# Eight experts' tokens gathered at once, from two float32r parts of x, in a decoder trunk's mixture of experts

## The chip, the cores and the metric

The kernel runs on one core of one Trainium2 chip. The time is what the device takes for one execution of the whole program, in microseconds. Before the change three runs gave 1404.0, 1407.16 and 1408.4 us (median 1407.16).

## What is computed

The reference is two decoder layers over 256 tokens of width 1024. Each layer runs four token mixers side by side behind one input projection, then a mixture of 64 experts of which each token takes 8, and one shared expert. All arrays are float32. The part that the change touches is the routed half of the mixture:

```
scores = sigmoid(x @ router_w)                  # 256 x 64
top_e  = the 8 experts of each token, by groups
g      = scores[top_e] / sum * 2.5
for each expert e, over its tokens t:
    h = silu(x[t] @ w_gate[e]) * (x[t] @ w_up[e])     # 1024 -> 256
    y[t] += g[t, e] * (h @ w_down[e])                 # 256 -> 1024
```

## The kernel before

Tokens stand on the partitions in two tiles of 128 (NT = 2), the width 1024 is worked as KD = 8 blocks k of 128. A channel d is d = 8 q + k, so block k of x is a view with a stride of eight elements.

**The expert stage** of a layer takes the 64 experts in 32 pairs. For each pair `pair(j, b)` on TensorE does, in this order: the gate and up products of both experts out of `wgu[b]` (L924, 32 matmuls, the two experts in the two column halves of the array); the first half of the scatter of the pair before; the transposes of the gated hidden rows (L941); the second half of the scatter (L881), a product of the transposed map `SelT` with the rows `Y2`, which stand as two float32r parts; the transposed map and gates of the next pair (L889, L891); and the down products (L961). Two pairs make one step of the loop, j over 16, b over 0 and 1. The weights of a pair are 6 MB (6.29 million bytes) in float32. They come over one queue of SyncE, two buffers deep: the buffers of gate and up are asked for again in halves h as soon as L924 has read each half (`gu_used`), the buffer of the down weights when L961 has read it (`dn_used`). SyncE issues strictly in this order: gate and up half 0, half 1, down, next pair.

**The gather** brings the tokens of an expert together: a 0/1 matrix `Sel` (token x slot, CAP = 64 slots an expert) is multiplied from the left by x, which gives `XG`, the gathered rows already transposed. x is split into three bfloat16 parts `X3`, so a block k of four experts takes 3 parts x 2 token tiles = 6 matmuls of 256 columns (L864). One gather serves two pairs (four experts): in the loop it is done in the pair with b = 1, blocks 0 to 3 between the gate/up products and the hidden transposes, blocks 4 to 7 after the first scatter half. Each bank of 512 columns holds two blocks; ScalarE copies bank 1 to `XG` (L991), VectorE bank 2 (L1673). `Sel` itself is made by VectorE (`selection`, L1249 with a 128x512 result), one selection for each four experts. The opening of the stage gathers the first two experts ahead of pair 0 and the next two in pair 0, in 48 matmuls of 128 columns each.

The split: ScalarE rounds x to the first part, VectorE subtracts, ScalarE rounds the rest, VectorE subtracts again, for two token tiles.

The loop's lines are written once and run by registers on every engine; each engine goes through its own list in order and waits on semaphores.

Of the kernel before, what the change touches and what calls it, by code (L numbers as in the profile page):

```python
# [19 lines left out]
P = 128  # L20
# [10 lines left out]
QUADS = EXPERTS // 4  # L31
# [40 lines left out]
for _name, _n in (("ident", P), ("before", P), ("ones", T), ("causal", SCORE), ("att_add", SCORE),  # L72
# [8 lines left out]
    norm2_loaded rms_in rms_out sel_ready selg_ready rank_next gathered xg_act xg_dve silu_done h_done ht_tr  # L81
# [4 lines left out]
def hybrid_kernel(nc, x_in, w_in, cols_in, rows_in, cst_in, w_out, router_w, e_gate, e_up, e_down,  # L86
                  sh_gate, sh_up, sh_down, out, debug=None, layers=DEPTH):
    with ExitStack() as ctx:
        def sb(name, n, dt=F32):
            return ctx.enter_context(nc.sbuf_tensor(name, [P, n], dt))  # L90
# [17 lines left out]
        last_pair2 = sb("last_pair2", 1, I32)  # L108
# [93 lines left out]
        def mscr16(*dims):  # L202

            n = 1
            for d in dims:
# [18 lines left out]
        some_sel = Sel.rearrange("p t e s -> p (t e s)")  # L224
        filler = view(misc, 0, 320).bitcast(BF16)

        X3 = [stage[:, 2048 + D * i:2048 + D * (i + 1)].bitcast(BF16).rearrange("p (t d) -> p t d", t=NT)
              for i in range(3)]
# [142 lines left out]
        x_rest = msem("x_rest")  # L371
        x_mid = msem("x_mid")
# [14 lines left out]
        def _(sp):  # L387
# [30 lines left out]
            for l in range(layers):  # L418
# [43 lines left out]
                last = sp.value_load(last_pair2[0:1, 0:1], min_val=PAIRS // 2 - 1, max_val=ROUNDS * PAIRS // 2 - 1)  # L462
                pairs2 = last + 1
                sp.sem_inc(in_experts, 1)
                with sp.Fori(0, last) as j:
                    for b in range(2):
                        load_gate_up(l, base, j + 1, b)
                        load_down(j + 1, b)
                sp.wait_ge(dn_used[1], base + last + 2)
                sp.sem_inc(sp_held, 1)  # L470

                if l + 1 < layers:
                    for gi in range(2):
                        load_in(l + 1, gi)
                    sp.reg_add(before_dp, before_dp, pairs2)
# [17 lines left out]
        def _(pe):  # L493
# [185 lines left out]
            for l in range(layers):  # L679
# [34 lines left out]
                if l:  # L714
                    keep_busy(ident16, some_sel, 4)
                else:
                    keep_busy(filler[:, 0:P], filler[:, P:5 * P], 8)
# [137 lines left out]

                xs = [x.rearrange("p t (q k) -> p t k q", k=KD) for x in X3]
# [28 lines left out]
                def transposed_map(j, b):  # L885

                    pe.wait_ge(S.selg_ready, j + 1)
                    for t in range(NT):
                        pe.transpose(selT_ps[:, t * P:(t + 1) * P], Sel[:, t, 2 * b:2 * b + 2, :], ident16)  # L889
                    for t in range(NT):  # L890
                        mm = pe.matmul(gate_ps, Sel[:, t, 2 * b:2 * b + 2, :], Gp[:, t, 2 * b:2 * b + 2, :],  # L891
# [4 lines left out]
                last = pe.value_load(last_pair2[0:1, 0:1], min_val=PAIRS // 2 - 1, max_val=ROUNDS * PAIRS // 2 - 1)  # L896
                pairs2 = last + 1
# [5 lines left out]
                gather(0, KD, 0, 2)  # L903
# [3 lines left out]
                def pair(j, b, first=False, final=False, opening=False):  # L907

                    g = 2 * j + b

                    if opening:
                        pe.wait_ge(S.xg_act, b + 1)
                        pe.wait_ge(S.xg_dve, b + 1)
                    else:
# [940 lines left out]
```

## Time and profile before

| | us |
|---|---|
| median of three runs | 1407.16 (1404.0 to 1408.4) |
| the profiled execution | 1405.24 |
| its span, first to last instruction | 1403.0 |
| TensorE busy | 1372.9 |
| VectorE busy | 606.4 |
| ScalarE busy | 288.6 |

The profiled execution lies 1.9 us under the median; 2.2 us of it are outside the span. The expert stages run from 196 to 693 us and from 889 to 1386 us of the span; in the forty slices of the profile they are the two stretches in which the DMA engines move some 400 GB/s. 2048 matmuls of L924 are 64 pairs of 32, so each layer goes through its experts once.

### The profile page before, as it was taken

The numbers are of one execution on the slowest core, as the hardware profiler recorded it, in microseconds if no ns is written. First come the engines' busy times: TensorE is split into PE (matmuls) and PEld (weight loads), VectorE is DVE, ScalarE is ACT, GpSimd is POOL, SyncE is SP. The second block draws the span as 40 slices with busy tenths as digits, with TensorE's granted clock in tenths as the row PEclk, the third lists the DMA queues.
The fourth block names the chain that finished last, engine by engine and source line by source line (L and its number), as shares of the span: only waits on it lengthen the run. The fifth ranks groups of instructions, "written<-read, shape, count | busy, mean of one in ns | idle before, by whom it ended". The sixth has DMA issues, their size and how long they took to land.

```text
span 1403.0 us, 20290 instructions
## 1 busy us (share of the span) xinstructions
PE 1372.9 (98%) x7317; PEld 720.9 (51%) x7318; DVE 606.4 (43%) x1383; ACT 288.6 (21%) x556; POOL 0.2 (0%) x4
## 2 busy tenths in 40 slices
PE   8999999999999999999999999999999999999995
PEld 7646544455444444554476455455444444554442
DVE  2455653334333433334454557334333433343335
ACT  3233211111111111111242332111111111111111
POOL 0000000000000000000000000000000000000000
PEclk9999999999999999999999999999999999999998
DMA  6733749999999999999455327699999999999991
GB/s 238 277 120 121 307 155 371 402 402 401 403 393 402 400 400 401 401 404 402 182 206 227 121 109 270 235 383 404 397 397 403 399 398 403 398 403 403 395 393 52
DMA packets 94996, 455.25 MB, mean 324 GB/s; under 512 B 6128, under 2 KB 6512, under 8 KB 75376
## 3 DMA queue, kind: packets, MB, share of 16 engines
q1 hardware_dynamic: 94960, 454.76, 82.3%
q8 instruction: 23, 0.38, 0.1%
q14 instruction: 13, 0.11, 0.0%
HBM read 453.69 MB, written 1.05 MB: 324 GB/s over the span
## 4 chain that ended last, share of the span: by engine, by line
PE 94%; DVE 3%; ACT 1%; DMA 1%; issue 1%; SPq 0%; DVEq 0%
PE ps L924 31%; PE ps L864 13%; PE ps L961 9%; PE psA L961 8%; PE psA L881 7%; PE ps L746 6%; PE ps L742 4%; PE psA L787 4%; PE ps L881 2%; PE psA L808 2%; PE psA L941 2%; PE ps L706 2%; DMA stage<-in_w_in 1%; PE psA L889 1%; PE psA L816 1%
## 5 line engine op out<-in xcount | busy, mean ns | idle before, releaser
L924 PE MATMUL ps<-wbuf,misc 128*64 128x512 f32 x2048 | 450.4, 592 | 0.0
L924 PEld LDWEIGHTS ps<-wbuf,misc 128*64 128x64 f32 x2048 | 147.2, 137 | 292.5 <-issue 292.5
L1709 DVE SCALAR_TENSOR_TENSOR misc<-misc,ps 128x256 f32<-128x256 f32 x64 | 30.8, 481 | 385.8 <-ACT misc L1203 385.8
L864 PEld LDWEIGHTS ps<-misc,stage 128*128 128x128 bf16 x1632 | 168.8, 145 | 35.5 <-issue 34.6
L864 PE MATMUL ps<-misc,stage 128*128 128x256 bf16 (+1 forms) x1632 | 183.1, 269 | 0.1
L1249 DVE TENSOR_TENSOR ACC<-ACC,psA 128x512 f32<-128x512 f32 x192 | 125.7, 682 | 5.2 <-PE psA L881 3.2
L961 PE MATMUL ps<-wbuf,misc 128*64 128x512 f32 x512 | 124.0, 605 | 0.0
L961 PE MATMUL psA<-wbuf,misc 128*64 128x512 f32 x512 | 120.7, 592 | 0.0
L881 PE MATMUL psA<-Y,SelT 128*128 128x512 f32 x384 | 116.0, 410 | 0.0
L746 PE MATMUL ps<-stage,XT 128*128 128x512 f32 x256 | 114.5, 602 | 0.0
L1203 ACT ACTIVATE misc<-ps 128x256 f32<-128x256 f32 x64 | 24.6, 385 | 410.9 <-PE ps L924 410.9
L1673 DVE COPY misc<-ps 128x512 f32<-128x512 f32 x64 | 44.2, 691 | 115.2 <-PE ps L864 115.2
L881 PEld LDWEIGHTS psA<-Y,SelT 128*128 128x128 f32 x384 | 67.4, 189 | 39.1 <-issue 27.6
L991 ACT ACTIVATE Y<-ps 128x512 fp32r<-128x512 f32 x64 | 38.2, 597 | 200.9 <-PE ps L961 200.9
L746 PEld LDWEIGHTS ps<-stage,XT 128*128 128x128 f32 x256 | 48.2, 193 | 56.6 <-issue 55.6
L961 PEld LDWEIGHTS psA<-wbuf,misc 128*64 128x64 f32 x512 | 36.8, 137 | 73.0 <-issue 73.0
L1249 DVE TENSOR_TENSOR Y<-psA,Y 128x512 fp32r<-128x512 f32 x64 | 44.2, 691 | 61.7 <-ACT Y L991 61.7
L1249 DVE TENSOR_TENSOR Y<-ps,Y 128x512 fp32r<-128x512 f32 x64 | 44.2, 691 | 52.4 <-ACT Y L991 52.4
L991 ACT ACTIVATE misc<-ps 128x512 f32<-128x512 f32 x64 | 38.3, 599 | 100.4 <-PE ps L864 100.4
L742 PE MATMUL ps<-XT,stage 128*128 128x256 f32 x256 | 57.2, 382 | 0.0
L787 PE MATMUL psA<-stage,XT 128*128 128x512 f32 x128 | 56.4, 593 | 0.0
L742 PEld LDWEIGHTS ps<-XT,stage 128*128 128x128 f32 x256 | 48.0, 190 | 8.2 <-issue 2.0
(275 smaller groups left out, 1038.2 us busy)
## 6 DMA issues: line engine op xcount, KB each, us to landing
wbuf<-in_exp_w_gate SPq DMA_DIRECT2D x128, 1024.0 KB, 10.5
wbuf<-in_exp_w_up SPq DMA_DIRECT2D x128, 1024.0 KB, 15.9
wbuf<-in_exp_w_down SPq DMA_DIRECT2D x64, 2048.0 KB, 13.7
stage<-in_w_in SPq DMA_DIRECT2D x12, 2048.0 KB, 7.7
stage<-in_w_out SPq DMA_DIRECT2D x8, 1024.0 KB, 6.7
rowp<-in_rows SPq DMA_DIRECT2D x4, 1024.0 KB, 6.6
stage<-in_w_in SPq DMA_DIRECT2D x2, 1024.0 KB, 4.8
wbuf<-in_sh_w_gate SPq DMA_DIRECT2D x2, 1024.0 KB, 4.8
```

What stands on the lines that cost most here:

```text
L706: mm = pe.matmul(ps[u][:, m * T + t * P:m * T + (t + 1) * P], w[:, k, m * P:(m + 1) * P], XT3[:, k, t * P:(t + 1) * P], start=(k == 0), st ...
L742: mm = pe.matmul(bank[:, m * T:(m + 1) * T], w[:, k, c:c + P], XT3[:, k, :], start=(k == 0), stop=(k == KD - 1))
L746: mm = pe.matmul(bank, XT3[:, k, h * P:(h + 1) * P], w[:, k, :], start=(k == 0), stop=(k == KD - 1))
L787: mm = pe.matmul(ps[4 + 2 * t + n], XT3[:, k, t * P:(t + 1) * P], wo[:, k, n * 512:(n + 1) * 512], start=(i == 0 and k == 2 * m), stop=(i ...
L864: mm = pe.matmul(ps[1 + at // 512][:, at % 512:at % 512 + n], xs[i // NT][:, i % NT, k, :], Sel[:, i % NT, e0:e0 + es, :], start=(i == 0), ...
L881: mm = pe.matmul(ps[SCATTER_BANK[q]], SelT[1 - b][:, t * P:(t + 1) * P], Y2[:, i, n * 512:(n + 1) * 512], start=(i == 0), stop=(i == 1))
L924: mm = pe.matmul(ps[0][64 * e:64 * e + CAP, :], XG[:, k, CAP * (2 * b + e):CAP * (2 * b + e + 1)], wgu[b][:, e, :, k, :], start=(k == 0), ...
L961: mm = pe.matmul(ps[3 + n][64 * e:64 * e + CAP, :], HT[:, k, CAP * e:CAP * (e + 1)], wdn[b][:, e, k, n * 512:(n + 1) * 512], start=(k == 0 ...
L991: return act.activation(o, i, ACT.Copy)
L1249: return dve.tensor_tensor(o, a, b, op)
L1673: dve.tensor_copy(XG[:, k, CAP * e.start:CAP * e.stop], ps[2].rearrange("p (k s) -> p k s", k=k.stop - k.start)).then_inc(S.xg_dve, 1)
L1709: dve.scalar_tensor_tensor(Hh, HS, gslot, ps[0][:, F:2 * F], ALU.mult, ALU.mult)\
```

## The change

The loop's unit is now four pairs (an octet o, eight experts), and everything of the gather goes by octets.

- x is split into two float32r parts `X2`, written in the order of the channel blocks, so that block k is contiguous: one rounding copy on ScalarE and one subtraction on VectorE for each token tile, where there were two of each.
- `selection(o)` makes the 0/1 matrix of eight experts twice: `SelR` in float32r for the gather, and `Sel` in bfloat16 for the transposed maps, each with a result of 128x1024.
- `gather(o, ks)` takes 2 parts x 2 token tiles = 4 matmuls of 512 columns for a block k. A block now fills a bank. The two banks alternate, so from k = 2 on TensorE waits for the copy of block k - 2.
- In the loop the gather of the next octet stands in the fourth pair (p = 3), blocks 0 to 3 and 4 to 7 where the two halves stood. The other three pairs have none. The opening gathers all eight experts ahead of pair 0.
- `XG` is eight tiles of 128x512, four of them in the memory of `XT`.

SyncE issues the same loads of the same sizes in the same order.

```diff
-        Sel = mscr16(NT, 4, CAP)
-        Gp = mscr16(NT, 4, 4)
+        Sel = view(stage, 7168, NT * 4 * CAP).bitcast(BF16).rearrange("p (t e s) -> p t e s", t=NT, e=8)
+        Gp = mscr16(NT, 8, 4)
-        XG = mscr(KD, 4 * CAP)
+        XG = [*(mscr(8 * CAP) for _ in range(4)), *(view(XT, 8 * CAP * i, 8 * CAP) for i in range(4))]
...
+        X2r = sb_over("stage", 2048, "X2", 2 * NT * D, F32R)
+        X2 = [X2r[:, NT * D * i:NT * D * (i + 1)].rearrange("p (t k q) -> p t k q", t=NT, k=KD) for i in range(2)]
+        Xk = Xv.rearrange("p t (q k) -> p t k q", k=KD)
+        SelR = sb_over("misc", 4608, "SelR", NT * 8 * CAP, F32R)[:, :].rearrange("p (t e s) -> p t e s", t=NT, e=8)
...
-                def gather(k0, ks, e0, es):
-
-                    n = es * CAP
-                    for k in range(k0, k0 + ks):
-                        at = (k - k0) * n
-                        for i in range(3 * NT):
-                            mm = pe.matmul(ps[1 + at // 512][:, at % 512:at % 512 + n], xs[i // NT][:, i % NT, k, :],
-                                           Sel[:, i % NT, e0:e0 + es, :], start=(i == 0), stop=(i == 3 * NT - 1))
-                        if (at + n) % 512 == 0:
-                            mm.then_inc(S.gathered, 1)
+                def gather(o, ks):
+
+                    for k in ks:
+                        if k >= 2:
+                            pe.wait_ge((S.xg_act, S.xg_dve)[k % 2], 4 * o + k // 2)
+                        for i in range(2 * NT):
+                            mm = pe.matmul(ps[1 + k % 2], X2[i // NT][:, i % NT, k, :], SelR[:, i % NT],
+                                           start=(i == 0), stop=(i == 2 * NT - 1))
+                        mm.then_inc(S.gathered, 1)
...
-                    split = b == 0 or final
-                    if first:
-                        gather(0, KD, 2, 2)
-                    elif split:
+                    ahead = p == 3 and not final
+                    if ahead:
+                        pe.wait_ge(S.sel_ready, o + 2)
+                        gather(o + 1, range(KD // 2))
+                    elif not first:
                         scatter(g, b, g + 2, halves=(0,))
-                    else:
-                        pe.wait_ge(S.sel_ready, j + 2)
-                        gather(0, KD // 2, 0, 4)
...
-                    tt(Sel, slot, over(mine, CAP), ALU.is_equal).then_inc(S.sel_ready, 1)
-                    dve.tensor_copy(Gp, Gs[:, :, bass.ds(e0, 4), :]).then_inc(S.selg_ready, 1)
+                    tt(SelR, slot, over(mine, CAP), ALU.is_equal).then_inc(S.sel_ready, 1)
+                    tt(Sel, slot, over(mine, CAP), ALU.is_equal).then_inc(S.sel16_ready, 1)
+                    dve.tensor_copy(Gp, Gs[:, :, bass.ds(e0, 8), :]).then_inc(S.selg_ready, 1)
...
-                gathered_bank(2, slice(4, 8), slice(0, 2))
+                for k in range(1, KD, 2):
+                    gathered_bank(0, k)
```

TensorE at the opening of a layer's expert stage, ahead of the first gate/up product. Before:

```order
L864 MATMUL ps1<-misc,stage 128x128 [waits sel_ready0]
L864 MATMUL ps1<-misc,stage 128x128 x23
L864 MATMUL ps2<-misc,stage 128x128 x24
L889 MATMUL psA<-misc 128x128 [waits selg_ready0]
```

The same place now:

```order
L873 MATMUL ps1<-SelR_50,X2_49 128x512 [waits sel_ready0]
L873 MATMUL ps1<-SelR_50,X2_49 128x512 x3
L873 MATMUL ps2<-SelR_50,X2_49 128x512 x4
L873 MATMUL ps1<-SelR_50,X2_49 128x512 [waits xg_act0]
L873 MATMUL ps1<-SelR_50,X2_49 128x512 x3
L873 MATMUL ps2<-SelR_50,X2_49 128x512 [waits xg_dve0]
L873 MATMUL ps2<-SelR_50,X2_49 128x512 x3
```

48 matmuls of 128 columns for two experts have become 32 of 512 columns for eight (four more blocks follow in the same way), and from the third block on each waits for a copy of ScalarE (`xg_act`) or VectorE (`xg_dve`).

VectorE at the same opening; SelR and stage (the new place of Sel) are the two 0/1 matrices, L1694 and L1691 the sums that start `ACC`. Before:

```order
L1249 TENSOR_TENSOR misc<-cst,misc 128x512
L1657 COPY misc<-misc 128x32
L1659 TENSOR_SCALAR misc<-misc 128x2x4 [waits sel_ready0]
L1694 SCALAR_TENSOR_TENSOR ACC<-X,psA 128x512 [waits sho_done,x_split,rank_next0]
L1694 SCALAR_TENSOR_TENSOR ACC<-X,psA 128x512 [waits sho_done] x2
L1673 COPY misc<-ps2 128x4x128 [waits gathered0]
```

Now:

```order
L1251 TENSOR_TENSOR SelR_50<-cst,misc 128x1024
L1251 TENSOR_TENSOR stage<-cst,misc 128x1024
L1654 COPY misc<-misc 128x64
L1657 TENSOR_SCALAR misc<-misc 128x2x8 [waits sel16_ready0,sel_ready0]
L1691 SCALAR_TENSOR_TENSOR ACC<-X,psA 128x512 [waits sho_done,x_split,rank_next0]
L1691 SCALAR_TENSOR_TENSOR ACC<-X,psA 128x512 [waits sho_done] x2
L1671 COPY misc<-ps2 128x512 [waits gathered0] x2
L1671 COPY XT<-ps2 128x512 [waits gathered0] x2
```

The three sums stand ahead of the copies out of bank 2 as they did, but TensorE's fourth block now waits for the first of these copies.

TensorE in the loop, from the end of the gate/up products of the pair that gathers. Before (b = 1, every second pair):

```order
L924 MATMUL ps0<-wbuf,misc 64x512 [waits gu_loaded11]
L924 MATMUL ps0<-wbuf,misc 64x512 x7
L864 MATMUL ps1<-misc,stage 128x256 [waits sel_ready0]
L864 MATMUL ps1<-misc,stage 128x256 x11
L864 MATMUL ps2<-misc,stage 128x256 x12
L941 MATMUL psA<-cst,misc 128x128 [waits st_done0,ht_done0,h_done0]
```

Now (p = 3, every fourth pair):

```order
L930 MATMUL ps0<-wbuf,XT 64x512 [waits gu_loaded11]
L930 MATMUL ps0<-wbuf,XT 64x512 x7
L936 REGISTER_ALU
L873 MATMUL ps1<-SelR_50,X2_49 128x512 [waits sel_ready0]
L873 MATMUL ps1<-SelR_50,X2_49 128x512 x3
L873 MATMUL ps2<-SelR_50,X2_49 128x512 x4
L871 ISA
L873 MATMUL ps1<-SelR_50,X2_49 128x512 [waits xg_act0]
L873 MATMUL ps1<-SelR_50,X2_49 128x512 x3
L873 MATMUL ps2<-SelR_50,X2_49 128x512 [waits xg_dve0]
L873 MATMUL ps2<-SelR_50,X2_49 128x512 x3
L941 REGISTER_ALU
```

## Rows read from the trace of the kernel before

**Rows 1.** The page: busy time, and the DMA engines' rate in forty slices.

```profile
PE 1372.9 (98%) x7317; PEld 720.9 (51%) x7318; DVE 606.4 (43%) x1383; ACT 288.6 (21%) x556; POOL 0.2 (0%) x4
...
GB/s 238 277 120 121 307 155 371 402 402 401 403 393 402 400 400 401 401 404 402 182 206 227 121 109 270 235 383 404 397 397 403 399 398 403 398 403 403 395 393 52
```

**Rows 2.** Timeline (start, length, what): three successive gate/up products on TensorE.

```profile
510.41 7.04 PE L924 MATMUL ps<-wbuf,misc 128*64 128x512 f32 x32
...
523.52 7.04 PE L924 MATMUL ps<-wbuf,misc 128*64 128x512 f32 x32
...
541.69 7.04 PE L924 MATMUL ps<-wbuf,misc 128*64 128x512 f32 x32
```

**Rows 3.** Chain that ended last, 600 to 660 us: half a gather, half a scatter.

```profile
624.42 2.77 PE ps L864 x24
...
627.42 0.93 PE psA L881 x4
628.35 2.68 PE ps L864 x24
```

**Rows 4.** Up-weight loads (L412) issued in 230 to 270, and in 590 to 630 us.

```profile
DMA to landing us min/median/max: 11.1/13.2/14.9
...
DMA to landing us min/median/max: 17.2/19.1/21.0
```

**Rows 5.** The same, issued in 930 to 970 and in 1290 to 1330 us.

```profile
DMA to landing us min/median/max: 11.4/13.2/14.9
...
DMA to landing us min/median/max: 16.8/18.7/21.2
```

**Rows 6.** Layer one: first up load of the stage, last one, and its product.

```profile
200.41 0.42 SPq L412 DMA_DIRECT2D wbuf<-in_exp_w_up  x1
...
DMA to landing us min/median/max: 8.9/8.9/8.9
...
656.67 2.13 SPq L412 DMA_DIRECT2D wbuf<-in_exp_w_up  x1
...
DMA to landing us min/median/max: 20.9/20.9/20.9
...
679.95 7.04 PE L924 MATMUL ps<-wbuf,misc 128*64 128x512 f32 x32
```

**Rows 7.** Layer two: the same five.

```profile
893.31 0.42 SPq L412 DMA_DIRECT2D wbuf<-in_exp_w_up  x1
...
DMA to landing us min/median/max: 9.1/9.1/9.1
...
1349.99 2.25 SPq L412 DMA_DIRECT2D wbuf<-in_exp_w_up  x1
...
DMA to landing us min/median/max: 20.5/20.5/20.5
...
1372.80 7.04 PE L924 MATMUL ps<-wbuf,misc 128*64 128x512 f32 x32
```

**Rows 8.** Timeline of the opening of the expert stage, layer one.

```profile
190.16 0.69 DVE L1249 TENSOR_TENSOR misc<-cst,misc 128x512 bf16<-128x512 f32 x1 [1.25 <-issue]
...
190.91 3.16 PE L864 MATMUL ps<-misc,stage 128*128 128x128 bf16 x48
191.09 1.88 DVE L1694 SCALAR_TENSOR_TENSOR ACC<-X,psA 128x512 f32<-128x512 f32 x3
...
195.96 7.09 PE L924 MATMUL ps<-wbuf,misc 128*64 128x512 f32 x32
```

**Rows 9.** The same of layer two, where TensorE came to the gather later.

```profile
881.38 0.69 DVE L1249 TENSOR_TENSOR misc<-cst,misc 128x512 bf16<-128x512 f32 x1 [1.00 <-DVE misc L1249]
...
883.82 3.13 PE L864 MATMUL ps<-misc,stage 128*128 128x128 bf16 x48
```

**Rows 10.** The page's groups: a float32 product, and a copy out of PSUM.

```profile
L746 PE MATMUL ps<-stage,XT 128*128 128x512 f32 x256 | 114.5, 602 | 0.0
...
L1673 DVE COPY misc<-ps 128x512 f32<-128x512 f32 x64 | 44.2, 691 | 115.2 <-PE ps L864 115.2
```

More of the change, by code:

```diff
@@ L30 @@
 PAIRS = EXPERTS // 2
-QUADS = EXPERTS // 4
+OCTETS = EXPERTS // 8
 TOP_K = 8
@@ L943, in pair @@
                     mm.then_inc(S.ht_tr, 1)
-                    if not split:
+                    if ahead:
                         scatter(g, b, g + 2, halves=(0,))
-                        pe.wait_ge(S.xg_act, 2 * j + 3)
-                        pe.wait_ge(S.xg_dve, 2 * j + 3)
-                        gather(KD // 2, KD // 2, 0, 4)
+                        gather(o + 1, range(KD // 2, KD))
                     if not first:
@@ L966, in _ @@
                 pe.sem_inc(in_experts, 1)
-                pair(0, 0, first=True, opening=True)
-                pair(0, 1, opening=True)
-                with pe.Fori(1, last) as j:
-                    for b in range(2):
-                        pair(j, b)
-                pair(last, 0)
-                pair(last, 1, final=True)
-                scatter(2 * pairs2, 0, 2 * pairs2 + 1)
+                for p in range(4):
+                    pair(0, p, opening=True)
+                with pe.Fori(1, last) as o:
+                    for p in range(4):
+                        pair(o, p)
+                for p in range(4):
+                    pair(last, p, final=True)
+                scatter(4 * octets, 0, 4 * octets + 1)
                 if l + 1 < layers:
-                    keep_busy(ident16, some_sel, 16)
-                pe.reg_add(before_dp, before_dp, pairs2)
+                    keep_busy(ident16, some_ones, 16)
+                pe.reg_add(before_dp, before_dp, 2 * octets)
         @block.scalar
@@ L1218, in pair @@
                         else:
-                            act.wait_ge(dn_used[b], base + j + 2)
+                            act.wait_ge(dn_used[b], use)
                         copy(Y2[:, 0, s], ps[3 + n]).then_inc(S.ys_hi, 1)
                 act.sem_inc(in_experts, 1)
-                pair(0, 0, first=True)
-                pair(0, 1)
-                with act.Fori(1, last) as j:
-                    for b in range(2):
-                        pair(j, b)
-                pair(last, 0)
-                pair(last, 1, final=True)
+                for p in range(4):
+                    pair(0, p, opening=True)
+                with act.Fori(1, last) as o:
+                    for p in range(4):
+                        pair(o, p)
+                for p in range(4):
+                    pair(last, p, final=True)
                 act.activation(spare, ones[:, 0:1], ACT.Sqrt)
@@ L1699, in _, with pair @@
                     start_sum(q)
-                gathered_bank(2, slice(4, 8), slice(0, 2))
+                for k in range(1, KD, 2):
+                    gathered_bank(0, k)
                 map_columns(0, 0)
                 start_sum(3)
-                def pair(j, b, first=False, final=False, ahead=True):
-                    g = 2 * j + b
+                def pair(o, p, opening=False, final=False):
+                    g, b = 4 * o + p, p % 2
                     dve.wait_ge(S.silu_done, g + 1)
@@ L1728, in _ @@
                 dve.sem_inc(in_experts, 1)
-                pair(0, 0, first=True)
-                pair(0, 1)
-                with dve.Fori(1, last) as j:
-                    for b in range(2):
-                        pair(j, b)
-                pair(last, 0, ahead=False)
-                pair(last, 1, final=True, ahead=False)
-                dve.wait_ge(S.acc_done, 8 * pairs2 + ACC0 - 4)
+                for p in range(4):
+                    pair(0, p, opening=True)
+                with dve.Fori(1, last) as o:
+                    for p in range(4):
+                        pair(o, p)
+                for p in range(4):
+                    pair(last, p, final=True)
+                dve.wait_ge(S.acc_done, 16 * octets + ACC0 - 4)
                 dve.wait_ge(S.norm2_loaded, 16)
```

178 lines of the change are left out of this document (87 added, 91 removed).

## The prediction, made before the change was run

> **What bounds the kernel now.** I read the page's busy times first, then the DMA rate by slices. TensorE is busy for 1372.9 of 1403.0 us and looks like the only bound; but in the two expert stages the DMA engines run at 400 GB/s and do not fall off it [rows 1]. So two resources are near their end, and the next question is which has slack.
>
> TensorE's pace comes from the starts of the gate/up products [rows 2]: 523.52 - 510.41 = 13.11 us for a pair without a gather, 541.69 - 523.52 = 18.17 us for one with it, 31.28 us for two, 15.64 us a pair. On the chain that ended last it is TensorE from one to the next [rows 3].
>
> The weights' pace is in the time from issue to landing of the up loads. If the queue kept up, it would be constant. It grows: the median is 13.2 us at 250 us and 19.1 us at 610 us [rows 4], 5.9 us in 360 us, which are 23.0 pairs: 0.257 us a pair. In layer two it is 18.7 - 13.2 = 5.5 us in the same stretch [rows 5], 0.239 us a pair. The slowest part of the DMA stream therefore needs 15.64 + 0.25 = **15.89 us a pair**, more than TensorE. It is already the slower one; it only started with slack, which it spends. The reader is to see this in the landing times alone: no wait for a load shows up anywhere before.
>
> What slack is left at the end: the last up load of layer one was issued at 656.67 and landed 20.9 us later, at 677.6; it holds blocks 4 to 7, which pair 31 reads from half way through its product, 679.95 + 3.43 = 683.4 (a little under half of its 7.04 us). Slack 5.8 us [rows 6]. In layer two 1349.99 + 20.5 = 1370.5 against 1372.80 + 3.43 = 1376.2: 5.7 us [rows 7]. **A faster TensorE can take these 5.8 and 5.7 us, and no more, unless the stream itself starts earlier or runs faster.**
>
> **The change, part by part.**
>
> *The gather in the loop.* Before, a gather is 24 + 24 matmuls in 2.77 + 2.68 = 5.45 us [rows 3], 0.1135 us for 256 columns; two in four pairs are 10.9 us. The new matmul has float32r operands on both sides and 512 columns: the nearest row is the scatter, of that very kind, 4 in 0.93 us [rows 3], 0.233 us. 32 of them are 7.4 us in four pairs. The other end is the float32 product, 114.5 / 256 = 0.447 us [rows 10]; I take 0.233, since the scatter's operands are of the same type. What a gather adds to a pair is less than its length, since it covers about 0.4 us of waiting for the hidden rows: before 18.17 - 13.11 = 5.06 us, twice 10.1; now 7.4 - 0.4 = 7.0 us, once. The new waits for the copies: a block takes TensorE 0.93 us, the copy of the other bank 0.69 us on VectorE [rows 10] and some 0.2 us of signals, so it is tight; between 0 and 0.3 us for each of six waits, I take 0.3 us in all. Behind such a wait stand the hidden transposes and the scatter. Four pairs then cost TensorE 62.56 - 10.1 + 7.3 = 59.8 us, **14.94 us a pair**, 0.7 us less than before and 0.95 us less than the weights need.
>
> *What the weights allow.* At 15.89 against 14.94 us TensorE uses up the slack about 0.95 us a pair, and from the middle of the layer waits for loads at some gate/up products of pairs 0 to 2 of an octet (13.1 us of work against 15.89 us of stream). All that was gained is given back there.
>
> *The opening.* Now TensorE gathers eight experts before pair 0. VectorE's 0/1 matrix took 0.69 us for 512 columns [rows 8]; 1024 take between 1.2 and 1.4, so the gather starts 0.6 us later, at 191.5. Blocks 0 to 2 run to 194.3. Block 3 needs VectorE to have copied block 1, and VectorE first makes the second matrix (1.25), the gate copy and rank step (0.35) and three sums (1.88) [rows 8]: from 191.4 to 194.9, plus the copy 0.69, 195.6. Five more blocks at 0.93 end at 200.3. Before, the gather ended at 190.91 + 3.16 = 194.1. The rest up to the product at 195.96 is unchanged: **+6.3 us**, with a little for waits 6.5. In layer two TensorE comes to the gather only at 883.82, so that VectorE's longer selection is covered [rows 9]: 32 x 0.233 = 7.4, against 3.13, and about 0.6 us for the three sums that still stand before the first copy: **+4.9 us**. Nothing else is late there, as the sums' inputs are ready. The first up load is issued behind half of product 0, so the stream starts later by the same amounts; this is the price that counts.
>
> *What the stream gets back.* From the landing of the first up load, 200.41 + 8.9 = 209.3, to the last, 677.6, it took 468.3 us [rows 6]. Between them lie 29 pairs and one third, 88 thirds of 15.89 / 3 = 5.297 us, 466.1 us. The 2.2 us are early idleness while TensorE was gathering in its first two pairs. Now these have no gather, and the stream isn't starved. Layer two: 1370.5 - 902.4 = 468.1 us [rows 7], so 2.0 us.
>
> *The sum.* Layer one: the last up load lands at 209.3 + 6.5 + 466.1 = 681.9, its half product could start 683.4 before: -1.5 us. Layer two: 902.4 + 4.9 + 466.1 = 1373.4 against 1376.2: -2.8 us. Together **-4.3 us**. Pair 31's down weights land 5.3 us later and are wanted 6.1 us later, so they hold nothing up.
>
> *Edits at no cost.* The split of x loses two ScalarE copies and two VectorE subtractions for each layer; they lay beside shared products on TensorE, so nothing is gained. The selection in the loop (two wide results in place of one) puts some 1.8 us (2 x 1.25 - 0.69) ahead of VectorE's second-part rows of that pair; the scatter that reads them comes after the next gate/up product, 6.9 us on. If that cover were gone it would cost 1.8 us in each octet. SyncE's list is the same loads in the same order.
>
> **A page beside it.** The landing times show that one part of the stream falls behind while the rate over all engines stays at 400 GB/s [rows 1, 4]. The Trainium skill, page "DMA: Bandwidth & Descriptors", section "iDMA fabric — 4 AXI ports for 8 engines, asymmetric across TPBs", says that a bulk load runs at the pace of its slowest engine, and gives 408.7 GB/s for a load stream alone. By that figure, an estimate: 6.29 MB in 15.4 us a pair, some 15 us less for each layer than by the rows, and a time of about 1371 us.
>
> **The rivals.**
>
> *The stream can go faster than 15.89.* It was never asked to: TensorE's pace set the demand, and the slow part may be slowed by the others. Then TensorE bounds all of it. Before, 15 gathers of 5.06 us and one in pair 0 that cost between 0 and 3.2 (I take 2): 77.9 us; now 7 of 7.3, 51.1 us: -26.8 us a layer, with the opening -20.3 and -21.9, together -42: 1363 us. Against it: the slow part was behind from the start and its backlog only grew, so it never rested. Part of this is likelier than all: each 0.1 us a pair faster gives 2.9 us a layer.
>
> *The stream is the bound and turns out slower.* The two layers differ by 0.02 us a pair already. Its place is the waits of gate/up products for `gu_loaded`. Each 0.1 us a pair costs 2 x 2.9 us once TensorE no longer covers it: the change loses from 15.89 + 0.07 = 15.96 us on. At 16.15 the sum is -4.3 + 15.2 = +11 us: 1417 us. The kernel before would not feel such a pace, since it ends with 5.8 us of slack; that makes this a one-sided risk. A longer opening works the same way, us for us.
>
> *The gather runs at the float32 pace.* 32 x 0.447 = 14.3 us: four pairs take 66.7 us of TensorE, 16.7 a pair, now above the stream. The opening costs 6.9 us more. Per layer 13.4 - 7 (first two pairs) + 7 x 4.1 = +35, together +70: 1475 us. That would also be the case in which the change doesn't do what it says. Against it: the scatter's row.
>
> **How the numbers follow.** The four executions on record (1404.0, 1405.24, 1407.16, 1408.4) have their middle at 1406.2; the sum stands against the profiled one, 1405.24 - 4.3 = 1400.9, and from that middle 1401.9. I predict **1402 us**. A measurement tells about 0.3%, 4.2 us, so the likeliest case lies on the border. Chances: stream-bound at 15.8 to 16.0 us a pair 0.66 (1395 to 1409; faster 0.30, same 0.28, slower 0.08); faster stream 0.18 (1363 to 1395); slower stream or opening 0.13 (slower 0.11, same 0.02); float32 pace 0.03. Together faster 0.48, same 0.30, slower 0.22. The range 1388 to 1412 leaves out about half of the faster stream and half of the slower one.
>
> **What would show each step.** Product starts 13.1 us apart for pairs 0 to 2 and about 20.4 for p = 3 in the first half of a layer; later an octet of 63.5 us with waits for loads, about 2.7 us at one of its products. A gather matmul of 0.233 us. The first gate/up product at 202.5 and, from the start of its layer, 4.9 us late in the second. Slack of the last up load zero. Landing times that stop growing once TensorE waits. Wrong if an octet takes 60 us to the end (the stream had more), if it takes over 64 (less), or if a gather matmul is above 0.3 us.

## The result and the profile after

| | before | after |
|---|---|---|
| median of 4 executions each | 1406.02 us (1404.0 to 1408.4) | **1364.16 us** (1362.23 to 1365.41) |
| profiled execution, and its span | 1405.24 us, 1403.0 us | 1364.28 us, 1362.4 us |

The ratio is **0.971, 95% interval 0.9687 to 0.9732**: 2.9% faster. The forecast was 1402 us with a range of 1388 to 1412. The result lies outside it, at the fast end of the first rival (1363 us). The prediction gave 0.18 to all of that rival, from 1363 to 1395 us.

The page of the kernel after: busy times, rate in forty slices, and the groups of the second half of the gate/up product and of the gather.

```profile
PE 1327.6 (97%) x6198; PEld 646.1 (47%) x6198; DVE 616.5 (45%) x1347; ACT 288.6 (21%) x552; POOL 0.2 (0%) x4
...
GB/s 230 301 124 124 273 106 357 412 413 413 415 412 413 413 415 413 413 413 414 305 198 251 116 72 314 129 403 414 413 413 413 414 415 413 413 414 415 413 413 144
...
L930 PE MATMUL ps<-wbuf,XT 128*64 128x512 f32 x1024 | 230.7, 592 | 0.9 <-DMA wbuf<-in_exp_w_up 0.8
...
L873 PE MATMUL ps<-SelR,X 128*128 128x512 f32 x512 | 129.7, 405 | 1.5 <-DVE misc L1671 0.9
```

TensorE is busy 45 us less than before [rows 1]. The DMA engines moved 412 to 415 GB/s in nearly every slice of the expert stages, where before it was about 400. The same bytes came faster than in the kernel before. And TensorE waited for a load of expert weights 0.8 us in the whole kernel.

The timeline of one octet of the kernel after, products (L930) and gather (L873) only: start, length, what. A product is printed in two pieces, as its second half reads another buffer.

```profile
480.78 3.60 PE L930 MATMUL ps<-wbuf,misc 128*64 128x512 f32 x16
...
487.75 4.11 PE L873 MATMUL ps<-SelR,X 128*128 128x512 f32 x16
...
492.85 3.96 PE L873 MATMUL ps<-SelR,X 128*128 128x512 f32 x16
...
501.31 3.60 PE L930 MATMUL ps<-wbuf,misc 128*64 128x512 f32 x16
...
514.43 3.60 PE L930 MATMUL ps<-wbuf,misc 128*64 128x512 f32 x16
...
527.47 3.60 PE L930 MATMUL ps<-wbuf,misc 128*64 128x512 f32 x16
...
540.51 1.89 PE L930 MATMUL ps<-wbuf,misc 128*64 128x512 f32 x8
```

Against [rows 2]: the pair with the gather takes 501.31 - 480.78 = 20.53 us, the other three 13.12, 13.04 and 13.04. An octet of four pairs is 540.51 - 480.78 = 59.73 us, 14.93 us a pair, from the first octet nearly to the last. The prediction had 59.8. On the chain that ended last, the two halves of this gather take 4.04 and 3.80 us, 0.245 us for each of the 32 matmuls with the waits for the copies in it.

Landing of the up loads (now L420) issued in 230 to 270, 590 to 630, 930 to 970 and 1290 to 1330 us, then of the second up load of pair 7 (issued at 283.37) and of pair 31 (at 642.01), both of layer one:

```profile
DMA to landing us min/median/max: 11.2/16.2/18.4
...
DMA to landing us min/median/max: 17.8/20.8/21.4
...
DMA to landing us min/median/max: 12.8/15.8/18.8
...
DMA to landing us min/median/max: 18.9/20.6/20.9
...
283.37 0.37 SPq L420 DMA_DIRECT2D wbuf<-in_exp_w_up  x1
...
DMA to landing us min/median/max: 14.9/14.9/14.9
...
642.01 2.31 SPq L420 DMA_DIRECT2D wbuf<-in_exp_w_up  x1
...
DMA to landing us min/median/max: 21.2/21.2/21.2
```

They grow as before [rows 4, 5]. But the last two rows give the pace itself: landed at 283.37 + 14.9 = 298.3 and at 642.01 + 21.2 = 663.2, 364.9 us for 24 pairs, **15.21 us a pair**. The prediction took 15.89 for the fastest that the stream can do. The products of pair 31 in both layers, in the timeline:

```profile
659.98 2.31 PE L930 MATMUL ps<-wbuf,misc 128*64 128x512 f32 x10
...
1331.18 3.60 PE L930 MATMUL ps<-wbuf,misc 128*64 128x512 f32 x16
1335.53 0.65 PE L930 MATMUL ps<-wbuf,XT 128*64 128x512 f32 x2 [0.75 <-DMA wbuf<-in_exp_w_up]
```

The first read its last load at 659.98 + 3.43 = 663.4, with a slack of 0.2 us. The second waited for it. The chain that ended last, from 1322 to 1346 us:

```profile
1314.85 20.64 DMA wbuf<-in_exp_w_up
1335.49 0.04 issue
1335.53 3.65 PE ps L930 x16
```

So TensorE bounded the stage until its last pair, and there the weights had just caught up with it. The two bounds meet at this kernel.

The opening in layer one, in the timeline; [...] is the idle time ahead and what ended it:

```profile
190.60 1.23 DVE L1251 TENSOR_TENSOR SelR<-cst,misc 128x1024 fp32r<-128x1024 f32 x1 [1.25 <-issue]
191.74 1.22 DVE L1251 TENSOR_TENSOR stage<-cst,misc 128x1024 bf16<-128x1024 f32 x1
...
191.88 3.07 PE L873 MATMUL ps<-SelR,X 128*128 128x512 f32 x12 [0.63 <-DVE SelR L1251]
...
193.28 1.88 DVE L1691 SCALAR_TENSOR_TENSOR ACC<-X,psA 128x512 f32<-128x512 f32 x3
...
195.08 0.68 DVE L1671 COPY misc<-ps 128x512 f32<-128x512 f32 x1
...
195.82 5.15 PE L873 MATMUL ps<-SelR,X 128*128 128x512 f32 x20 [0.87 <-DVE misc L1671]
...
202.88 2.37 PE L930 MATMUL ps<-wbuf,misc 128*64 128x512 f32 x10
```

Against [rows 8]: the matrix takes 1.23 us, the gather begins at 191.88, waits 0.87 us ahead of block 3 for VectorE's copy, and the product starts at 202.88 where it started at 195.96: +6.9 us (forecast +6.5, at 202.5).

Where the 41 us came from, read at the start of pair 31's product: layer one 659.98 against 679.95, **-20.0 us**; layer two 1331.18 against 1372.80, -41.6 us, so **-21.7 us** more. Behind it 0.9 us of waiting in that product. The rival had -20.3 and -21.9.

### The profile page after: what moved, and what is told of

Its sections match the earlier page's. It is cut to its first block, busy times and chain, and to the rows that moved or that the text cites. A ratio compares the mean times of both kernels' runs of the same rounds, so it can differ in the third digit from the quotient of the medians.

```text
span 1362.4 us, 17708 instructions
## 1 busy us (share of the span) xinstructions
PE 1327.6 (97%) x6198; PEld 646.1 (47%) x6198; DVE 616.5 (45%) x1347; ACT 288.6 (21%) x552; POOL 0.2 (0%) x4
## 4 chain that ended last, share of the span: by engine, by line
PE 89%; DVE 4%; DMA 4%; ACT 1%; SPq 1%; issue 1%; DVEq 0%
PE ps L930 31%; PE ps L873 9%; PE ps L965 8%; PE psA L965 8%; PE psA L889 7%; PE ps L757 6%; PE ps L753 4%; PE psA L798 4%; DMA wbuf<-in_exp_w_up 3%; PE psA L819 2%; PE ps L889 2%; PE psA L945 2%; PE ps L717 2%; DMA stage<-in_w_in 1%; PE psA L898 1%
## 5 line engine op out<-in xcount | busy, mean ns | idle before, releaser
L930 PE MATMUL ps<-wbuf,XT 128*64 128x512 f32 x1024 | 230.7, 592 | 0.9 <-DMA wbuf<-in_exp_w_up 0.8
L930 PE MATMUL ps<-wbuf,misc 128*64 128x512 f32 x1024 | 230.7, 592 | 0.0
L930 PEld LDWEIGHTS ps<-wbuf,XT 128*64 128x64 f32 x1024 | 73.4, 137 | 147.6 <-issue 144.4
L930 PEld LDWEIGHTS ps<-wbuf,misc 128*64 128x64 f32 x1024 | 73.4, 137 | 146.5 <-issue 146.5
L873 PE MATMUL ps<-SelR,X 128*128 128x512 f32 x512 | 129.7, 405 | 1.5 <-DVE misc L1671 0.9
L965 PE MATMUL ps<-wbuf,misc 128*64 128x512 f32 x512 | 124.0, 605 | 0.0
L873 PEld LDWEIGHTS ps<-SelR,X 128*128 128x128 f32 x512 | 89.9, 188 | 44.4 <-issue 11.8
L995 ACT ACTIVATE Y<-psA 128x512 fp32r<-128x512 f32 x64 | 38.2, 597 | 67.9 <-PE psA L965 67.9
## 6 DMA issues: line engine op xcount, KB each, us to landing
wbuf<-in_exp_w_gate SPq DMA_DIRECT2D x128, 1024.0 KB, 15.2
```

The source lines that it names most:

```text
L873: mm = pe.matmul(ps[1 + k % 2], X2[i // NT][:, i % NT, k, :], SelR[:, i % NT], start=(i == 0), stop=(i == 2 * NT - 1))
L930: mm = pe.matmul(ps[0][64 * e:64 * e + CAP, :], XG[k][:, CAP * (2 * p + e):CAP * (2 * p + e + 1)], wgu[b][:, e, :, k, :], start=(k == 0), ...
L965: mm = pe.matmul(ps[3 + n][64 * e:64 * e + CAP, :], HT[:, k, CAP * e:CAP * (e + 1)], wdn[b][:, e, k, n * 512:(n + 1) * 512], start=(k == 0 ...
L995: return act.activation(o, i, ACT.Copy)
```

## The experiments

Two questions. What were the growing landing times, if not the stream's limit? And which part of the change does the work: the grouping by eight, or the two parts of x? Each kernel was timed beside the kernel before on its chip.

### The kernel before, once more

No edit; what is asked is whether the growth repeats.

> The kernel before, looked at again. Question: was the growing landing time of the up loads (13.2 to 19.1 us over a layer, 0.25 us a pair) a property of the one execution or chip, or of the kernel? Theory 'execution' (a slower DMA engine or two on that chip): here the landing time stays flat or grows at another pace, not 0.25. Theory 'demand' (the tail falls behind whenever TensorE asks for a pair every 15.64 us): it grows by 0.25 us a pair again. Theory 'kernel' (this program's loads are capped at 15.89 us a pair): the same growth. Time 1404 to 1408 us in all.

1402.45 us in one execution, span 1400.2. Pair 7's and pair 31's second up load of layer one:

```profile
281.56 0.37 SPq L412 DMA_DIRECT2D wbuf<-in_exp_w_up  x1
...
DMA to landing us min/median/max: 15.2/15.2/15.2
...
656.96 0.67 SPq L412 DMA_DIRECT2D wbuf<-in_exp_w_up  x1
...
DMA to landing us min/median/max: 19.3/19.3/19.3
```

The stream took (656.96 + 19.3 - 281.56 - 15.2) / 24 = 15.81 us a pair, 15.77 in layer two. The growth is real, but it differs from one execution to the next: 0.17 us a pair here, 0.13 in layer two, against 0.24 and 0.26 from the same loads in the first trace. That alone doesn't fit a fixed capacity of 15.89.

### Two of the three bf16 parts

```diff
-                        for i in range(3 * NT):
+                        for i in range(2 * NT):
...
-                                           Sel[:, i % NT, e0:e0 + es, :], start=(i == 0), stop=(i == 3 * NT - 1))
+                                           Sel[:, i % NT, e0:e0 + es, :], start=(i == 0), stop=(i == 2 * NT - 1))
```

The third part of x (and its share of the gathered rows) is left out; all else is the kernel before, gathers for four experts included.

> The kernel before with the gather made of the first two bfloat16 parts of x alone, 4 matmuls a block in place of 6 (the third part is left out of the result). TensorE's pair falls from 15.64 to about 14.7 us; nothing else moves. Theory 'kernel' (stream capped at 15.89): the end of each layer moves by no more than the 5.8 us of slack and the 1 us of the shorter opening, about 1393 us. Theories 'execution' and 'demand' (stream can do 15.21 once asked): the last up load lands at 208.3 + 88 x 5.07 = 654.5 where its use was 683.4, about 28 us a layer, near 1350 us.

**1354.74 us** (two executions, 1354.14 and 1355.33), ratio 0.9647 (0.9617 to 0.9676). TensorE's pairs are 13.12 and 16.41 us, 14.77 a pair. The same two loads, and the product at the end of layer one:

```profile
278.53 0.37 SPq L412 DMA_DIRECT2D wbuf<-in_exp_w_up  x1
...
DMA to landing us min/median/max: 15.9/15.9/15.9
...
638.32 2.20 SPq L412 DMA_DIRECT2D wbuf<-in_exp_w_up  x1
...
DMA to landing us min/median/max: 21.1/21.1/21.1
...
655.17 3.60 PE L924 MATMUL ps<-wbuf,misc 128*64 128x512 f32 x16
659.41 3.65 PE L924 MATMUL ps<-wbuf,misc 128*64 128x512 f32 x16 [0.64 <-DMA wbuf<-in_exp_w_up]
```

(659.42 - 294.43) / 24 = 15.21 us a pair, in layer two as well. With loads of the same size and order, in the same grouping as before, the stream went 0.6 to 0.7 us a pair faster as soon as TensorE asked for it. A capacity of 15.89 is refuted, with nothing of the change's layout or grouping in the kernel. Landing times also stop growing, at about 21 us. The issue of the load then takes 2.20 us where it took 0.37 at pair 7.

### The changed kernel with a slower TensorE

```diff
+                    if p == 1 and not opening:
+                        keep_busy(ident16, some_ones, 13)
```

Thirteen matmuls whose result nobody reads stand behind one product of each octet but the first of a layer, so that an octet takes about as long as four pairs did before.

> The changed kernel with 13 idle bfloat16 matmuls of 512 columns (0.215 us each, 2.8 us) put behind the gate/up product of the second pair of every loop octet, so that TensorE takes 62.5 us for four pairs, as before. Theory 'demand': the landing time of up loads grows again by 0.25 us a pair, to some 19 us at the end of the layer. Theory 'execution' or 'kernel': it does not grow, since 15.64 us is more than the 15.21 us the stream needs. Time 1364 + 2 x 7 x 2.8 = 1403 us, less the first octet's.

1398.47 us (1396.35 to 1399.86), ratio 0.9955 (0.9931 to 0.9979). Octets of 62.31 us, 15.58 a pair. The time is TensorE's again: 2.58 us more in each octet than after, 14 octets, 36 us, of which 34 to 35 are there. So in the changed kernel a microsecond added to TensorE is nearly a microsecond of time. The landing times do **not** grow here: 14.9 us for pair 7's load and 15.4 for pair 31's, in layer two 16.2 and 14.9. The stream took 15.6 and 15.5 us a pair, which is what it was asked for. So a demand of 15.6 us a pair does not by itself make landing times grow, as the theory "demand" had it.

### The changed kernel with a faster TensorE

```diff
-                        for i in range(2 * NT):
+                        for i in range(n):
...
-                        gather(o + 1, range(KD // 2))
+                        gather(o + 1, range(KD // 2), n=1)
...
-                        gather(o + 1, range(KD // 2, KD))
+                        gather(o + 1, range(KD // 2, KD), n=1)
```

The loop's gathers run the first of their four matmuls for each block; three quarters of the product are left out.

> The changed kernel with one matmul of four in each block of the gathers in the loop (the gathered rows are then a partial product; the opening gather is whole). TensorE's four pairs fall from 59.7 to about 54.5 us, 13.6 a pair, far under what the weights need. If the stream's floor is 15.21 us a pair (413 GB/s), TensorE must now wait for loads at most gate/up products, the pace stays 15.21 and the time stays at 1361 to 1364 us. If the stream can still go faster, the pace falls below 15.2 and the time by 2.9 us a layer for each 0.1 us.

1362.59 us (two executions, 1362.4 and 1362.78), ratio 0.9702 (0.9674 to 0.9731). Its page, then the windows view (stretch, busy time of each engine, clock, DMA share, GB/s):

```profile
L930 PE MATMUL ps<-wbuf,XT 128*64 128x512 f32 x1024 | 232.3, 595 | 32.6 <-DMA wbuf<-in_exp_w_up 32.3
L930 PE MATMUL ps<-wbuf,misc 128*64 128x512 f32 x1024 | 231.8, 594 | 6.9 <-DMA wbuf<-in_exp_w_up 6.9
```

```profile
300.00:600.00 300.00, 279.41 (x1280) 109.44 (x1276) 123.04 (x240) 51.18 (x100) 0.00 (x0) 1.00 1.02 414
950.00:1250.00 300.00, 281.67 (x1295) 111.30 (x1296) 125.44 (x247) 51.57 (x101) 0.00 (x0) 1.00 1.02 414
```

Now TensorE waits 39.2 us for loads, the landing time stands at 20.6 to 21.2 us, and the stream goes at 15.20 us a pair, 414 GB/s. **This is the real floor** of these loads, read in a kernel that wants more than it can have. It is the pace that the changed kernel already ran at, so that taking most of the gather away is worth only 1 to 2 us.

### Five of the six matmuls

```diff
-                        for i in range(3 * NT):
+                        for i in range(3 * NT - 1):
...
-                                           Sel[:, i % NT, e0:e0 + es, :], start=(i == 0), stop=(i == 3 * NT - 1))
+                                           Sel[:, i % NT, e0:e0 + es, :], start=(i == 0), stop=(i == 3 * NT - 2))
```

In the kernel before, one of the six matmuls of each block is left out. It makes a demand between that of before and the floor. The rival to a common floor was that one part of the stream has a pace of its own, about 15.8, to the end.

> The kernel before with five of the six matmuls in each block (the third part of the second token tile is left out of the result). TensorE's pair is 15.19 us, just under the stream's 15.21. Question: with TensorE at 15.64 the stream's tail needed 15.8 to 15.9 us a pair, at 14.7 it needed 15.21. Theory 'tail with a fixed pace of 15.8 whenever the other engines keep up': landing times of the up loads grow by 0.6 us a pair, to 21 us before the middle of the layer, and TensorE waits. Theory 'one common floor, which the tail reaches once all engines are behind': growth below 0.1 us a pair, about 1378 us.

1374.4 us, one execution. TensorE's pace came out at 15.21 us a pair, by chance just the floor. From pair 3 to 7, 7 to 11 and so on to 31 in layer one, the stream's pace was 15.93, 15.65, 15.33, 15.23, 15.21, 15.21, 15.21 us: it first falls behind as before, then keeps step. Slack stays at 8.0 us from pair 15 to pair 31. A part with a fixed pace of 15.8 would have lost another 0.6 us a pair there, 9 us, so layer one refutes it, as the two parts above did. Layer two is less clean: 15.88 at first and between 15.23 and 15.67 behind that, 15.38 on the whole, and it ends with 6.2 us. So the stream still lagged there by 0.17 us a pair, where the theory of one common floor expected under 0.1.

### The grouping by eight alone

```diff
-                        for i in range(2 * NT):
-                            mm = pe.matmul(ps[1 + k % 2], X2[i // NT][:, i % NT, k, :], SelR[:, i % NT],
-                                           start=(i == 0), stop=(i == 2 * NT - 1))
+                        for i in range(3 * NT):
+                            mm = pe.matmul(ps[1 + k % 2], xs[i // NT][:, i % NT, k, :], Sel[:, i % NT],
+                                           start=(i == 0), stop=(i == 3 * NT - 1))
...
```

The changed kernel with the three bf16 parts of the kernel before, and the splitting of x as there.

> The changed kernel with only the other half of the change: octets, one gather in the fourth pair and all eight experts at the opening, but x in three bfloat16 parts and 6 matmuls of 512 columns a block. 48 x 0.216 = 10.4 us a gather. TensorE's four pairs: 62.56 - 10.1 + 10.0 = 62.4 us, the opening 3 us longer than the changed kernel's. Theory: the regrouping alone gives nothing: the first two pairs gain 7 us a layer, the opening loses 9, 1403 to 1410 us. Rival (the regrouping carries the gain, by fewer waits): under 1390 us.

1404.12 us (1402.26 to 1405.55), ratio 0.9987 (0.997 to 1.0004): no change that these runs can tell. An octet is 62.48 us where four pairs of before are 62.56, so 15.62 a pair. But look at pair 7's and pair 31's second up load:

```profile
290.29 0.37 SPq L420 DMA_DIRECT2D wbuf<-in_exp_w_up  x1
...
DMA to landing us min/median/max: 13.8/13.8/13.8
...
665.02 0.42 SPq L420 DMA_DIRECT2D wbuf<-in_exp_w_up  x1
...
DMA to landing us min/median/max: 14.8/14.8/14.8
```

Nearly the same demand on average, and hardly any growth: 15.66 us a pair, against 15.88 and 15.81 in the two traces of before.

### The two float32r parts alone

```diff
-                        for i in range(3 * NT):
-                            mm = pe.matmul(ps[1 + at // 512][:, at % 512:at % 512 + n], xs[i // NT][:, i % NT, k, :],
-                                           Sel[:, i % NT, e0:e0 + es, :], start=(i == 0), stop=(i == 3 * NT - 1))
+                        for i in range(2 * NT):
+                            mm = pe.matmul(ps[1 + at // 512][:, at % 512:at % 512 + n], X2[i // NT][:, i % NT, k, :],
+                                           SelR[:, i % NT, e0:e0 + es, :], start=(i == 0), stop=(i == 2 * NT - 1))
...
```

The kernel before with x in two float32r parts in channel-block order, gathers for four experts as before.

> The kernel before with only the first half of the change: x in two float32r parts in channel-block order, SelR beside Sel, but still one gather for four experts in every second pair and two experts at the opening. Theory 'fewer matmuls, not octets': 4 matmuls of 256 columns a block at 0.117 us (half of the scatter's 0.233) are 3.7 us a gather against 5.45, a pair takes 14.75 us, the opening 2.1 us against 3.2: the layer then runs into the weights' floor of 15.21 us a pair as the run with two bfloat16 parts did, 1354 us, 10 us under the changed kernel, whose stream starts 5 to 7 us later in each layer. Rival: float32r needs wide rows; at 128 or 256 columns it runs at the float32 product's pace (0.22 us for 256 columns), a gather is 7 us, and the time is 1430 us or more.

**1363.02 us** (1360.15 to 1366.91), ratio 0.9712 (0.9681 to 0.9744): the whole gain of the change, without its grouping. That the time would be like that of the two bf16 parts missed by 9 us. TensorE's pace is 14.92 us a pair, 0.15 more than there. Its timeline shows why, with the opening first:

```profile
203.80 3.79 PE L871 MATMUL ps<-SelR,X 128*128 128x128 f32 x32
...
517.57 2.19 PE L871 MATMUL ps<-SelR,X 128*128 128x256 f32 x16
```

32 matmuls of 128 columns take 3.79 us, 0.118 each. The 16 of 256 columns take 2.12 us on the chain that ended last, and the other half of that gather 1.91 us, so 0.119 to 0.133 each: half the columns are hardly cheaper. (The rival's 0.22 us for 256 columns did not come.) The gathers of two experts in the opening pay that price twice, and pair 0 takes 15.3 us there where it takes 13.7 with two bf16 parts. A gather in the loop costs 0.3 us more than there, 4.6 us for the 15 of a layer. This kernel never waited for a load of expert weights: its last up load had 0.8 and 1.2 us of slack, so that TensorE alone sets its time, where the kernel with two bf16 parts had run into the stream. The stream took 15.92 us a pair from pair 3 to pair 7 of layer one, then 15.21.

### The opening's copies first

```diff
-                for q in range(3):
-                    start_sum(q)
-                for k in range(1, KD, 2):
-                    gathered_bank(0, k)
+                gathered_bank(0, 1)
+                start_sum(0)
+                gathered_bank(0, 3)
+                start_sum(1)
+                gathered_bank(0, 5)
+                start_sum(2)
+                gathered_bank(0, 7)
```

The changed kernel, with the 0.87 us pause of its opening taken out. The kernel after ran beside it as it is, and had been run once more in the set of the kernels above:

> The changed kernel, with VectorE's work in the opening of each expert stage put in another order: the copy of block 1 now stands ahead of the three start sums, and the copies of blocks 3, 5 and 7 stand between them. In the changed kernel TensorE paused 0.87 us there in layer one before block 3, because VectorE came to the copy of block 1 late. Theory (both bounds meet at the end of each layer, and each begins with the opening, so that the opening is paid us for us): the first gate/up product starts 0.7 to 0.9 us earlier in layer one and 0 to 0.3 us earlier in layer two, and the time falls by as much, 0.7 to 1.2 us in all, to 1362.5 beside a changed kernel of 1363.5. Rival (only one bound counts at the end, and it doesn't begin with the opening): no change, or a stage whose slack grows by the 0.9 us. A second rival: the sums, now spread between the copies, make a later copy late, and TensorE pauses at block 5 or 7 in place of block 3; then the first product starts no earlier.

> The changed kernel once more, as it is, beside the kernel with the copies first: a difference of 1 us can't be read from sets of runs of different hours. 1363 to 1365 by every theory. Its slack at the last up load should again be between 0 and 0.5 us in both layers; a slack above 1 us would say that the two bounds don't meet in each execution.

> The changed kernel as it is, for comparison on one chip: 1362 to 1365 us, stream at 15.21 us a pair, TensorE at 14.93.

Copies first: **1359.65 us** (1359.28 to 1361.67), ratio 0.9689 (0.9674 to 0.9704). After, beside it: 1362.75 (1361.53 to 1365.85), ratio 0.9712 (0.9695 to 0.9729); in the earlier set 1363.49 (1363.0 to 1363.61). The opening of layer one with copies first:

```profile
191.57 8.15 PE L873 MATMUL ps<-SelR,X 128*128 128x512 f32 x32 [0.62 <-DVE SelR L1251]
...
201.63 3.65 PE L930 MATMUL ps<-wbuf,misc 128*64 128x512 f32 x16
```

Gather to product is 10.06 us, against 11.00 in both layers of the kernel beside it: no pause, 0.94 us for each layer, 1.9 in all. It was expected as 0.7 to 1.2 in all, since layer two was thought to be covered; its gather there pauses 0.86 us as well. The medians differ by 3.1 us. The other 1.2 us is not accounted for and is of the size by which executions differ; the two intervals overlap, so how much more than 1.9 us it is worth is not settled. In the kernel after beside it, the product at the end of each layer waited 0.3 and 0.9 us for its last up load, where a slack of 0 to 0.5 us was expected: in this execution too the two bounds meet to within 1 us, with the stream slightly the later one. Copies first is the fastest of the kernels that compute everything.

### What they show together

The stream's pace worked out as above, from pair 7's to pair 31's second up load, beside TensorE's pace (us a pair):

| kernel | gather groups | TensorE | stream, layer one / two |
|---|---|---|---|
| before | four | 15.64 | 15.88 / 15.90 |
| before, once more | four | 15.64 | 15.81 / 15.77 |
| three parts, by eight | eight | 15.62 | 15.66 / 15.65 |
| slowed after | eight | 15.58 | 15.59 / 15.52 |
| five of six | four | 15.21 | 15.30 / 15.38 |
| after | eight | 14.93 | 15.21 / 15.20 |
| two float32r parts | four | 14.92 | 15.21 / 15.21 |
| two bf16 parts | four | 14.77 | 15.21 / 15.21 |
| quarter gather | eight | less, it waits for loads | 15.20 / 15.20 |

The stream has one floor, 15.2 us a pair. Above it, it runs at about the pace it is asked for; only with gathers in every second pair did it lag, by 0.1 to 0.26 us a pair. In the kernel before it did so although it could have gone 0.6 us a pair faster.

The traces also show which part of a load lagged. A load lands in 16 parts, and the trace has a time for each. For the second gate and up loads of a pair (32 parts, times from the issue of the up load, layer one), the kernel before had its first part at 9.0 us both at pair 7 and at pair 31, and its last at 15.3 and at 20.9. So the earliest parts kept up with the demand to the end, and only the late ones fell behind. In the kernel after the first part moved with the last: 9.3 and 14.9 us at pair 7, 15.7 and 21.2 at pair 31. With three parts by eight neither moved (9.2 and 13.8, then 9.2 and 14.8). The growing landing time of before was a few parts of each load drifting behind the others; in the kernel after it was the whole stream at its floor.

Why the late parts drift with gathers in every second pair is open: no run here shows what holds them back, and the drift itself varies between executions. That the grouping makes the difference rests on two traces of each kind at this demand, and the kernels by eight have a longer opening as well.

## Why the prediction was wrong

**What bounds the kernel now: the step that failed.** "The slowest part of the DMA stream therefore needs 15.64 + 0.25 = 15.89 us a pair." The growth was measured rightly and repeated, but it tells how fast the stream went, not how fast it must. The first term is TensorE's pace, that is the demand; a number that has the demand in it can't be a limit of the supply. With two parts the stream ran at 15.21 in the same code, and so it did in the changed kernel. Its own sign for this, an octet that takes 60 us to the end, is what came: 59.73. The sentence drawn from the wrong floor, that a faster TensorE "can take these 5.8 and 5.7 us, and no more", fell with it: the changed kernel took 20.0 and 21.7. And that the landing times alone show which resource is the slower one was wrong too, since only the late parts of each load were behind.

**The slack** was read rightly, and matters, but for another pace. At 15.21 against 14.93 a pair costs 0.28 us of slack; measured in layer one, it went from 6.7 us at pair 7 to 0.2 at pair 31. That it ran out just at the last pair, so that nearly all of TensorE's gain was kept, is a coincidence of these two paces and this many experts; the rival had not foreseen it either.

**The gather in the loop** was right: 0.233 us for a matmul, from the scatter's row, gave an octet of 59.8 us, and 59.73 was measured. The waits for loads "from the middle of the layer" didn't occur; there was 0.8 us of waiting, at the end of layer two.

**The waits for the copies** were right in size in the loop: 32 matmuls at 0.233 are 7.46 us, and 7.84 were measured, 0.4 us more against a forecast of 0.3. In the opening the path was foreseen (VectorE's sums ahead of the first copy), with +6.5 us in layer one (measured 6.9). In layer two the first product came at 873.75, 213.8 us behind the last one of layer one; before it was 208.9 us: +4.9 us, as forecast.

**"Us for us".** That the opening is paid in full fits the copies-first kernel: 1.9 us less of opening, 3.1 us (less sure) off the time.

**"What the stream gets back".** The 2.2 and 2.0 us of early idleness mostly stayed. From the landing of the first up load to that of the last, the changed kernel took 447.5 and 448.2 us; the 88 thirds at its own pace of 15.21 are 446.2, so 1.3 and 2.0 us remain. The term was small beside the wrong floor.

**The edits at no cost** were right: ScalarE's 288.6 us are unchanged, and the scatter's waits for VectorE are the 0.7 us that they were before.

**The page beside it.** The Trainium skill, "DMA: Bandwidth & Descriptors", in the section "iDMA fabric — 4 AXI ports for 8 engines, asymmetric across TPBs", has 408.7 GB/s for a load stream alone. The trace of the quarter gather shows 414 GB/s over 300 us, in the windows above. So the estimate from that figure of 15.4 us a pair and 1371 us was nearer than the 15.89 worked out from rows; and 408.7 against the 400 GB/s of the rows was a hint that the stream wasn't at its end.

**The rivals and the chances.** The first rival's mechanism and size are what happened: -42 us, measured -41.0 between the profiled executions. It was held unlikely for one reason, "the slow part was behind from the start and its backlog only grew, so it never rested". Being behind isn't being at its limit: with octets of 62.48 us it wasn't behind, and with five of six it fell behind and then kept step at 15.21. A backlog that only grows is no proof that it never rests. "Part of this is likelier than all" was wrong as well: the floor is only 0.28 us a pair slower than what the changed kernel asks for, and the slack covers that for a whole layer. The slower stream and the float32 pace did not occur.

## What to carry to other kernels

A queue whose landing times grow is being served more slowly than it is asked; that doesn't give its capacity, and an average rate of 400 GB/s doesn't either. Look at the first part of a load to land as well as the last: here it stayed at 9.0 us while the stream had room. To get the capacity, make a kernel that asks for more than it can have (leave work out of the engine that sets the pace) and read the rate when landing times stand still and the engine waits: one run would have turned this forecast. And when two bounds are near each other, test the parts of a change apart: here the two parts of x gave all of it (1363.02 us alone, against 1363.49 for the whole change in the same set), the grouping by eight nothing (1404.12).

## What the hardware showed that was not expected

- The loads' pace went with the pattern of demand and not with its mean alone: at 15.64 us a pair, 15.77 to 15.90 in two traces with gathers in every second pair; at 15.62 and 15.58, 15.52 to 15.66 in two traces with one in four.
- All weights at 414 GB/s and a landing time of 20.6 to 21.2 us is the steady state of a saturated stream here; 400 GB/s with growing landing times was not. In the one, all 16 parts of a load come late; in the other, only the last ones.
- A float32r matmul of 128 columns took 0.118 us and one of 512 columns 0.233 (the scatter in the chain of rows 3; 0.245 in the new gather, waits included); of 256 columns 0.119 to 0.133. So below 256 columns it hardly gets cheaper, where a bf16 one of 128 took 3.16 / 48 = 0.066 us [rows 8].
